# A low-rank gate product on Trainium2: one matmul operand, added up by GpSimd, in the place of two

## The chip, the cores and the metric

The kernel runs on one core of a Trainium2 chip. The core has five engines with queues of their own: PE (TensorE, the matmuls; its weight loads are shown apart as PEld), DVE (VectorE), ACT (ScalarE), POOL (GpSimd) and SP (SyncE, which here issues the DMAs). They meet only at semaphores. The metric is the device time in microseconds, the median of several runs.

## The reference

A decoder trunk of two layers, 256 tokens, model width 1024. Each layer is a mixer (gated linear attention, a recurrent branch, dilated attention, merged by gates) and a mixture of 16 experts. The part that matters here is the decay gate of the linear attention:

```
h = rmsnorm(x, norm1_gain)                       # 256 x 1024
proj = einsum('bsd,de->bse', h, w_in)            # g_low: 16 of its columns
log_alpha = log_sigmoid(einsum('bsr,rk->bsk', g_low, w_gate_up) + b_gate) / 16
cum = cumsum(log_alpha)                          # within chunks of 64 tokens
q_dec, k_inv = q * exp(cum), k * exp(-cum)
```

So `g_low` is the normed state times a 1024 x 16 matrix: the low-rank product of the title.

## The kernel before

The normed state stands transposed in SBUF, 128 partitions by 8 chunks by 256 tokens, in two fp32r parts: `hT_hi`, which ACT copies out of PSUM (L1155), and `hT_lo`, the rest, which DVE subtracts (L1484, function `first_hT_low`, once for each half of each of the two token tiles). Weights come from HBM in units of 2 MB, each cut into four pieces; a piece, too, is split, into `w_hi` (ACT, L1106) and `w_lo` (DVE, L1472, function `split_ahead`). A large product is then three matmuls to a chunk: hi by hi, lo by hi, hi by lo.

The order of a mixer's beginning is written out by hand. PE transposes the normed state (L574), then runs the first projection, of the values, from pieces 0 to 3 (`first_values`, L594), then the low-rank product (L692 to L697), then the projection for q and k from pieces 4 to 7 (`channel_major(J_QK, ...)`, L648). Each use of a piece waits for its `w_lo` (`wait_low`). DVE in the same stretch: the last part of `hT_lo` (`first_hT_low(1, 1)`, L1506), `split_ahead(J_VA, 0)` for the w_lo of pieces not yet done (L1511), a ladder of small dependent instructions on 128x4 tiles for the recurrent branch (L1515 to L1526), and `split_ahead(J_QK, PIECES - 1)` (L1530), which begins with piece 4.

The low-rank weights `low` are plain fp32, 32 columns for each of 8 chunks, in the parameter tile `prm`. Chunk `cc` writes to PSUM partitions 32*(cc % 4) and on, so four chunks go to four column groups of PE; ACT (L1166) takes the result, and `gate_up` (L702) sums the four groups.

GpSimd has one instruction of weight in the whole program: in layer 1 it makes `w_lo` of piece 0 (L1399). The tile `blk(14, 2)`, two blocks of the arena, is used by the norm's squares before the stretch in question and by the linear attention's scores after it.

Of the kernel before, what the change touches and what calls it, by code (L numbers as in the profile page):

```python
# [21 lines left out]
F32 = mybir.dt.float32  # L22
F32R = mybir.dt.float32r
I32 = mybir.dt.int32
ALU = mybir.AluOpType
# [5 lines left out]
T = 256  # L31
NT = T // P
DC = D // P
DEPTH = 2
# [86 lines left out]
def pieces_used(i):  # L121

    return sum(n != last_piece(PLAN[n][0]) for n in range(min(i + 1, len(PLAN) - PIECES)))
# [11 lines left out]
LOW = 32  # L135
# [11 lines left out]
def build(nc, x, positions, const, par, gain1, gain2, w_mix, w_gate, w_up, w_down, out):  # L147
    with ExitStack() as ctx:
# [64 lines left out]
        M0 = ctx.enter_context(nc.psum_tensor("M0", [P, 1024], F32))  # L213
        M1 = ctx.enter_context(nc.psum_tensor("M1", [P, 1024], F32))

        def c(name):
            a, b = CONST[name]
            return cst[:, a:b]

        def q(name):  # L220
            a, b = PAR[name]
            return prm[:, a:b]

        def blk(i, n=1, off=0, width=None):
            a = i * BLK + off
            return arena[:, a:a + (width or n * BLK)]

        def h0(a, b):
            return hn[:, a:b]
# [7 lines left out]


        hT = blk(12, 2).rearrange("p (c t) -> p c t", c=DC)
        lparts = [blk(14, off=P * t, width=P) for t in range(NT)]  # L240
        xn = blk(1, 2).rearrange("p (t d) -> p t d", t=NT)
        rope_tmp = blk(8, width=4 * P).rearrange("p (i r) -> p i r", i=4)
# [59 lines left out]


        hi_ready, lo_ready = Signal("hi_ready", len(PLAN)), Signal("lo_ready", len(PLAN) - 1)
        first_lo = Signal("first_lo", 1)
        piece_used = Signal("piece_used", pieces_used(len(PLAN) - 1))
        br_hi_ready, br_lo_ready = Signal("br_hi_ready", 3), Signal("br_lo_ready", 3)
        mgT_ps = Signal("mgT_ps", 2)
# [2 lines left out]
        norm1_half, hT_lo_half = Signal("norm1_half", NT), Signal("hT_lo_half", NT)  # L311
        taken = [Signal(f"taken{i}", JOBS // 2, BASE) for i in range(2)]
# [82 lines left out]
        def in_layout(i, flat):  # L395

            kind, at = MIXER_UNITS[PLAN[i][1]]
            if kind == "branch":
                return flat.rearrange("p (c n) -> p c n", n=512)
            return flat if kind == "out" or at in TIME_MAJOR else flat.rearrange("p (c n) -> p c n", c=DC)  # L400

        def source(i):

            _, k, n = PLAN[i]
            if MIXER_UNITS[k][0] == "branch":
                view = ring[:, k % MIX_RING, :].rearrange("p (c n) -> p c n", c=WC)
                half, n = n // 2, n % 2
                return view[:, 2 * n:2 * n + 2, half * 512:(half + 1) * 512]
            view = in_layout(i, ring[:, k % MIX_RING, :])
            if len(view.shape) == 2:  # L410
                return view[:, n * PIECE:(n + 1) * PIECE]
            width = view.shape[2] // PIECES
            return view[:, :, n * width:(n + 1) * width]

        def piece_of(parts, i):
            return in_layout(i, parts[:, i % PIECES, :])
# [125 lines left out]
        def _(pe):  # L542
            mm = nc.tensor.matmul
# [13 lines left out]
            start = 0  # L557
            for l in range(DEPTH):
# [68 lines left out]
                def parts_of(i, h_hi, h_lo):  # L627

                    wait_low(pe, l, i)
                    hi, lo = piece_of(w_hi, i), piece_of(w_lo, i)  # L630
                    return (hi, h_hi), (hi, h_lo), (lo, h_hi)
# [57 lines left out]
                if l == 0:  # L689
                    pe.wait_ge(more_consts_in, 16)  # L690
                low = q("low").rearrange("p (c r) -> p c r", c=DC)
                for cc in range(DC):  # L692
                    for k, part in enumerate((hT_hi, hT_lo)):
                        g = cc % 4 * LOW
                        last = mm(M0[g:g + LOW, 512:512 + T], low[:, cc, :], part[:, cc, :].bitcast(F32),
                                  start=cc < 4 and k == 0, stop=cc >= 4 and k == 1, skip_group_check=True)
                last.then_inc(low_ps.sem, 1)  # L697
                channel_major(J_QK, hT_hi, hT_lo)
                pe.wait_ge(low_sb.sem, low_sb.at(l, 1))
# [1 line left out]
                for g in range(2):  # L701
                    last = mm(M0[:, g * T:(g + 1) * T], prm[:, a + g * P:a + (g + 1) * P],  # L702
                              h0(0, T), start=True, stop=True)
# [24 lines left out]
                for g in range(2):  # L728
                    for t in range(NT):
                        for hh in range(2):  # L730
                            cols = slice(g * T + t * P, g * T + (t + 1) * P)
                            last = mm(M1[:, (hh * 4 + g * 2 + t) * P:(hh * 4 + g * 2 + t + 1) * P],
                                      k_inv[hh * DK:(hh + 1) * DK, cols], q_dec[hh * DK:(hh + 1) * DK, cols],
                                      start=True, stop=True)
                last.then_inc(gsc_ps.sem, 1)
                pe.wait_ge(lru_sig.sem, lru_sig.at(l, 2))
                for i in range(4):
                    last = nc.tensor.transpose(M0[:, i * P:(i + 1) * P], k_dec[:, i * P:(i + 1) * P], ident)
# [7 lines left out]
                for n in (0, 2, 1):  # L746
                    b = (n % 2) * CH
                    for g in range(2):
                        col = (512 if n % 2 == 0 else 0) + (n // 2 * 2 + g) * P
                        for hh in range(2):  # L750
                            kd = kdT[b:b + CH, (g * 2 + n // 2) * P + hh * DK:(g * 2 + n // 2) * P + (hh + 1) * DK]
                            vv = va[b:b + CH, (n // 2) * 512 + (2 * g + hh) * DV:(n // 2) * 512 + (2 * g + hh + 1) * DV]
                            last = mm(M0[hh * DK:(hh + 1) * DK, col:col + DV], kd, vv, start=True, stop=True)
# [29 lines left out]
                for b in range(NT * HG):  # L783
                    last = mm(M0[:, b:b + 1], gsq[:, b * P:(b + 1) * P], c("mean"), start=True, stop=True)
# [19 lines left out]
                for i in range(2):  # L804
                    last = mm(M0[:, i * 512:(i + 1) * 512], ones, gsq[:, i * 512:(i + 1) * 512],
                              start=True, stop=True)
# [80 lines left out]
                def out_product(t, cc, parts):  # L887
                    for half in range(2):
                        for k, (w, h) in enumerate(parts):
                            last = mm(slotp[t][:, half * 512:(half + 1) * 512], h[:, cc, t * P:(t + 1) * P],  # L890
                                      w[:, half * 512:(half + 1) * 512], start=cc == k == 0,
                                      stop=cc == DC - 1 and k == 2)
                    return last
# [3 lines left out]
                for cc in range(WC):  # L897
                    parts = parts_of(piece0 + cc, hT_hi, hT_lo)
                    for t in range(NT):
                        if cc == 0:  # L900
                            open_slot(J_OUT + t)
                        last = out_product(t, cc, parts)
# [4 lines left out]
                for t in range(NT):  # L907
                    for cc in range(WC, DC):
                        last = out_product(t, cc, parts_of(piece0 + cc, hT_hi, hT_lo))
# [8 lines left out]
                for t in range(NT):  # L918
                    pe.wait_ge(parts_sb.sem, parts_sb.at(l, t + 1))
                    last = mm(M1[:, 512 + t * NE:512 + (t + 1) * NE], lparts[t], c("fold"), start=True, stop=True)  # L920
# [7 lines left out]
                if l == 0:  # L928
# [4 lines left out]
                   skip_group_check=True).then_inc(rank_ps.sem, 1)  # L933
                mm(M1[:, 512:512 + NE], ones_r[:, :], member[:, 0:NE], start=True, stop=False, skip_group_check=True)
                mm(M1[:, 512:512 + NE], ones_r[:, :], member[:, NE:2 * NE], start=False, stop=True,
                   skip_group_check=True).then_inc(count_ps.sem, 1)
# [139 lines left out]
                start = end  # L1076
# [3 lines left out]
        def _(act):  # L1080
# [6 lines left out]
            for l in range(DEPTH):  # L1087
# [3 lines left out]
                def split_ahead(j, n):  # L1091

                    for i in range(high_parts[0], min(last_piece(j) + n + 1, len(PLAN))):
                        _, k, _ = PLAN[i]
                        slot = k % MIX_RING
                        if k == 0:
                            act.wait_ge(quarter[i], 16 * (l + 1))
                        elif all(PLAN[b][1] != k for b in range(i)):
                            act.wait_ge(mix_loaded[slot], arrivals(slot, l, k // MIX_RING + 1))
                        if i >= PIECES:  # L1100
                            before = i - PIECES
                            if before == last_piece(PLAN[before][0]):
                                act.wait_ge(job_done.sem, job_done.at(l, PLAN[before][0] + 1))
                            else:
                                act.wait_ge(piece_used.sem, piece_used.at(l, pieces_used(before)))
                        A(piece_of(w_hi, i), source(i), ACT.Copy).then_inc(hi_ready.sem, 1)  # L1106
                        high_parts[0] = i + 1
# [286 lines left out]

        @block.gpsimd
        def _(pool):
            for l in range(1, DEPTH):
                pool.wait_ge(hi_ready.sem, hi_ready.at(l, 1))
                nc.gpsimd.tensor_tensor(piece_of(w_lo, 0), source(0), piece_of(w_hi, 0), ALU.subtract)\  # L1399
                    .then_inc(first_lo.sem, 1)  # L1400


        @block.vector
# [650 lines left out]
```

## Time and profile before

| what | value |
|---|---|
| median of 3 runs | 1106.75 us (1106.3 to 1108.09) |
| the profiled execution, its own time | 1105.81 us |
| its span, first to last instruction | 1103.9 us |
| PE busy | 1084.5 us, 98% |
| DVE busy | 570.9 us, 52% |
| ACT busy | 470.3 us, 43% |
| POOL busy | 2.6 us, 5 instructions |
| DMA | 313.15 MB, mean 284 GB/s |

The profiled execution lies 0.94 us under the median, and 1.9 us of it lie outside the span. All times inside the program are counted from the span's start. A row of the timeline gives the start, the length, the engine, the line, the operation, what it writes and reads, and how many instructions are merged; in square brackets how long the engine was idle before, and what ended the idle time. Layer 0 begins at 0, layer 1 at about 551 us. A matmul in plain fp32 leaves two records.

### The profile page before, as it was taken

To read this page: it belongs to the slowest core of one execution; us is meant where nothing else is said; L and a number is where in the kernel's file an instruction comes from. 1 tells how busy PE (TensorE), PEld (TensorE's weight loads), DVE (VectorE), ACT (ScalarE), POOL (GpSimd) and SP (SyncE) were. 2 spreads that over 40 slices of the span, in tenths; PEclk is the share of its full clock that TensorE was granted. 3 is DMA by queue.
4 is the path that set the end of the run, shared out by engine and by line. 5 is a ranking of instruction groups with operands and counts; after the bars stand their busy time and mean duration, and the time that the engine had idled before them with its cause. 6 is when DMAs were issued, how large, how long until landed. Compare 5 with 4: busy or idle time off the path is not lost.

```text
span 1103.9 us, 14485 instructions
## 1 busy us (share of the span) xinstructions
PE 1084.5 (98%) x5868; PEld 752.5 (68%) x5868; DVE 570.9 (52%) x911; ACT 470.3 (43%) x758; POOL 2.6 (0%) x5
## 2 busy tenths in 40 slices
PE   8999999999999999999999999999999999999998
PEld 6998888888886344434479988888888753434433
DVE  6669774656565123223277687745665542313222
ACT  6677666565543001001266857656655410010101
POOL 0000000000000000000000000000000000000000
PEclk9999999999999999999999999999999999999999
DMA  9545544253877999999974354452349789999996
GB/s 379 226 153 189 193 153 153 84 221 153 311 293 311 429 428 429 426 427 427 421 275 182 129 194 153 167 213 87 145 163 368 255 371 430 427 427 426 429 428 275
DMA packets 24243, 313.15 MB, mean 284 GB/s; under 512 B 3184, under 2 KB 3312, under 8 KB 5744
## 3 DMA queue, kind: packets, MB, share of 16 engines
q1 hardware_dynamic: 23904, 312.22, 70.2%
q8 instruction: 47, 0.77, 0.3%
q14 instruction: 20, 0.16, 0.0%
q10 hardware_dynamic: 272, 0.00, 0.0%
HBM read 311.16 MB, written 1.05 MB: 283 GB/s over the span
## 4 chain that ended last, share of the span: by engine, by line
PE 87%; DMA 6%; DVE 4%; ACT 2%; issue 1%; DVEq 0%; SPq 0%; ACTq 0%
PE slot L665 35%; PE M L1013 16%; PE slot L1045 9%; PE slot L648 8%; DMA arena<-in_w_up 6%; PE slot L890 3%; PE slot L955 2%; PE slot L594 2%; PE M L848 1%; PE M L826 1%; PE slot L968 1%; PE M L968 1%; PE M L797 1%; PE M L837 1%; PE M L712 1%
## 5 line engine op out<-in xcount | busy, mean ns | idle before, releaser
L1472 DVE TENSOR_TENSOR w_lo<-ring,w_hi 128x1024 fp32r<-128x1024 f32 x198 | 238.0, 1223 | 145.9 <-ACT w_hi L1106 144.3
L1106 ACT ACTIVATE w_hi<-ring 128x1024 fp32r<-128x1024 f32 x200 | 207.7, 1054 | 96.3 <-PE slot L665 67.8
L665 PE MATMUL slot<-w_hi,hT_hi 128*128 128x512 f32 x480 | 192.0, 400 | 0.0
L665 PE MATMUL slot<-w_lo,hT_hi 128*128 128x512 f32 x480 | 187.2, 390 | 0.0
L665 PE MATMUL slot<-w_hi,hT_lo 128*128 128x512 f32 x480 | 187.0, 389 | 0.0
L1908 DVE TENSOR_TENSOR arena<-arena,M 128x512 f32<-128x512 f32 x16 | 11.0, 688 | 201.5 <-PE M L1013 201.5
L665 PEld LDWEIGHTS slot<-w_lo,hT_hi 128*128 128x128 f32 x480 | 90.1, 188 | 19.3
L665 PEld LDWEIGHTS slot<-w_hi,hT_hi 128*128 128x128 f32 x480 | 90.2, 188 | 18.6 <-issue 0.8
L665 PEld LDWEIGHTS slot<-w_hi,hT_lo 128*128 128x128 f32 x480 | 90.3, 188 | 18.2 <-issue 0.5
L648 PE MATMUL slot<-hT_hi,w_hi 128*128 128x256 f32 x256 | 73.4, 287 | 0.0
L648 PE MATMUL slot<-hT_hi,w_lo 128*128 128x256 f32 x256 | 72.4, 283 | 0.0
L648 PE MATMUL slot<-hT_lo,w_hi 128*128 128x256 f32 x256 | 72.4, 283 | 0.0
L1372 ACT ACTIVATE arena<-M 128x512 f32<-128x512 f32 x16 | 9.6, 599 | 139.7 <-PE M L1013 139.7
L1384 ACT ACTIVATE ys_hi<-slot,arena 128x512 fp32r<-128x512 f32 (+1 forms) x32 | 21.6, 675 | 105.9 <-PE slot L1045 105.9
L1922 DVE SCALAR_TENSOR_TENSOR ys_lo<-slot,arena,ys_hi 128x512 fp32r<-128x512 f32 (+1 forms) x32 | 23.3, 734 | 81.2 <-ACT ys_hi L1384 81.2
L1013 PE MATMUL M<-arena 128*64 128x512 f32 x288 | 64.1, 594 | 0.9 <-DMA arena<-in_w_up 0.9
L1045 PE MATMUL slot<-ring,arena 128*64 128x512 f32 (+1 forms) x288 | 62.6, 583 | 1.4 <-ACT arena L1374 1.4
L1374 ACT ACTIVATE arena<-slot 128x512 f32<-128x512 f32 x16 | 9.6, 600 | 126.5 <-PE slot L1032 126.5
L1013 PE MATMUL M<-ring_down,arena 128*64 128x512 f32 x256 | 56.7, 593 | 0.0
L1013 PE MATMUL M<-ring,arena 128*64 128x512 f32 x224 | 49.8, 592 | 0.0
L648 PEld LDWEIGHTS slot<-hT_hi,w_hi 128*128 128x128 f32 x256 | 49.1, 192 | 0.9 <-issue 0.8
L648 PEld LDWEIGHTS slot<-hT_lo,w_hi 128*128 128x128 f32 x256 | 49.1, 192 | 0.1
(302 smaller groups left out, 1652.1 us busy)
## 6 DMA issues: line engine op xcount, KB each, us to landing
ring<-in_w_mix SPq DMA_DIRECT2D x48, 2048.0 KB, 7.8
ring<-in_w_down SPq DMA_DIRECT2D x18, 2048.0 KB, 19.5
arena<-in_w_gate SPq DMA_DIRECT2D x12, 2048.0 KB, 19.0
ring_down<-in_w_gate SPq DMA_DIRECT2D x12, 2048.0 KB, 20.1
ring<-in_w_up SPq DMA_DIRECT2D x10, 2048.0 KB, 19.8
ring_up<-in_w_up SPq DMA_DIRECT2D x6, 2048.0 KB, 16.5
ring_odd<-in_w_up SPq DMA_DIRECT2D x6, 2048.0 KB, 20.8
arena<-in_w_up SPq DMA_DIRECT2D x6, 2048.0 KB, 22.2
```

The source lines that it names most:

```text
L594: last = mm(o[:, t * 512:(t + 1) * 512], h[:, 2 * n + cc, t * P:(t + 1) * P], w[:, n, cc * 512:(cc + 1) * 512], start=n == cc == k == 0, s ...
L648: last = mm(o[:, (n * tiles + m) * T:(n * tiles + m + 1) * T], w[:, cc, m * P:(m + 1) * P], h[:, cc, :], start=cc == k == 0, stop=cc == ro ...
L665: last = mm(o[:, t * 512:(t + 1) * 512], h[:, 2 * n + cc, t * P:(t + 1) * P], w[:, cc * 512:(cc + 1) * 512], start=n == cc == k == 0, stop ...
L890: last = mm(slotp[t][:, half * 512:(half + 1) * 512], h[:, cc, t * P:(t + 1) * P], w[:, half * 512:(half + 1) * 512], start=cc == k == 0, ...
L955: last = mm(o, part[:, t, cc * P:(cc + 1) * P], sel[:, t, :], start=t == k == 0, stop=t == NT - 1 and k == 1)
L968: last = mm(o[:, half * 512:(half + 1) * 512], selT[:, odd, t * P:(t + 1) * P], part[:, half * 512:(half + 1) * 512], start=k == 0, stop=k ...
L1013: last = mm(M0[i * CAP:(i + 1) * CAP, stage * FF:(stage + 1) * FF], xgT[:, cc, at:at + CAP], wv[:, i, cc % 4 * FF:(cc % 4 + 1) * FF], star ...
L1045: last = mm(o[i * CAP:(i + 1) * CAP, :], hTs[:, f * P + i * CAP:f * P + (i + 1) * CAP], wv[:, i, at + a:at + b], start=f == 0, stop=f == F ...
L1106: A(piece_of(w_hi, i), source(i), ACT.Copy).then_inc(hi_ready.sem, 1)
L1384: A(ys_hi[:, a:b], o, ACT.Copy, scale=gslot[:, odd:odd + 1])\
L1472: v.tensor_tensor(piece_of(w_lo, i), source(i), piece_of(w_hi, i), ALU.subtract)\
L1922: v.scalar_tensor_tensor(out=ys_lo[:, a:b], in0=o, scalar=gslot[:, odd:odd + 1], in1=ys_hi[:, a:b], op0=ALU.mult, op1=ALU.subtract)\
```

## The change

The low-rank product ran over both parts of the state in turn, 16 matmuls to a layer. It now reads one fp32 tile, `hT_both`, the sum of the two, in 8 matmuls. GpSimd makes the sum with one addition of 128x2048 in each layer, after both parts are complete, and PE waits for it (`both_ready`).

```diff
+        hT_both = blk(14, 2).rearrange("p (c t) -> p c t", c=DC)
...
+                pe.wait_ge(both_ready.sem, both_ready.at(l, 1))
                 for cc in range(DC):
-                    for k, part in enumerate((hT_hi, hT_lo)):
-                        g = cc % 4 * LOW
-                        last = mm(M0[g:g + LOW, 512:512 + T], low[:, cc, :], part[:, cc, :].bitcast(F32),
-                                  start=cc < 4 and k == 0, stop=cc >= 4 and k == 1, skip_group_check=True)
+                    g = cc % 4 * LOW
+                    last = mm(M0[g:g + LOW, 512:512 + T], low[:, cc, :], hT_both[:, cc, :],
+                              start=cc < 4, stop=cc >= 4, skip_group_check=True)
...
-            for l in range(1, DEPTH):
-                pool.wait_ge(hi_ready.sem, hi_ready.at(l, 1))
-                nc.gpsimd.tensor_tensor(piece_of(w_lo, 0), source(0), piece_of(w_hi, 0), ALU.subtract)\
-                    .then_inc(first_lo.sem, 1)
+            for l in range(DEPTH):
+                if l:
+                    pool.wait_ge(hi_ready.sem, hi_ready.at(l, 1))
+                    nc.gpsimd.tensor_tensor(piece_of(w_lo, 0), source(0), piece_of(w_hi, 0), ALU.subtract)\
+                        .then_inc(first_lo.sem, 1)
+                for t in range(NT):
+                    pool.wait_ge(hT_lo_half.sem, hT_lo_half.at(l, t + 1))
+                    pool.wait_ge(taken[t].sem, taken[t].at(l, 1))
+                nc.gpsimd.tensor_tensor(hT_both, hT_hi[:, :, :], hT_lo[:, :, :], ALU.add).then_inc(both_ready.sem, 1)
```

On PE, between the values (writing a `slot` of PSUM) and the projection for q and k, the low-rank product (writing `M`) stands like this before, its pairs of rows going on to the sixteenth:

```order
L594 MATMUL slot<-w_hi,hT_lo 128x512
L594 MATMUL slot<-w_lo,hT_hi 128x512
L695 MATMUL M<-hT_hi,prm 32x256 [waits more_consts_in,par_in]
L695 MATMUL M<-hT_lo,prm 32x256
L695 MATMUL M<-hT_hi,prm 32x256
L695 MATMUL M<-hT_lo,prm 32x256
```

And after the change, where all eight share one row:

```order
L595 MATMUL slot<-w_hi,hT_lo 128x512
L595 MATMUL slot<-w_lo,hT_hi 128x512
L696 MATMUL M<-arena,prm 32x256 x8
L649 MATMUL slot<-hT_hi,w_hi 128x256
L649 MATMUL slot<-hT_lo,w_hi 128x256
```

Nothing else on PE is moved; the product has one operand less to run over.

On POOL the whole program before, with its waits, after the start-up:

```order
L1395 UNCONDITIONAL_BRANCH [waits barrier_Pool_Activation_PE_DVE_SP_gather]
L1399 ISA
L1399 TENSOR_TENSOR w_lo<-ring,w_hi 128x1024 [waits hi_ready]
```

And after the change:

```order
L1396 UNCONDITIONAL_BRANCH [waits barrier_Pool_Activation_PE_DVE_SP_gather]
L1406 ISA
L1406 TENSOR_TENSOR arena<-hT_hi,hT_lo 128x2048 [waits hT_lo_half,taken1,taken0]
L1401 TENSOR_TENSOR w_lo<-ring,w_hi 128x1024 [waits hi_ready]
L1406 TENSOR_TENSOR arena<-hT_hi,hT_lo 128x2048 [waits hT_lo_half,taken1,taken0]
```

The two additions stand around the old subtraction. In the program's order each addition comes after the two parts of the state are complete, which is when DVE has done `first_hT_low(1, 1)`.

## Rows read from the trace of the kernel before

**Rows 1.** The page's span and part 1: busy us (share of span) xinstructions.
```profile
span 1103.9 us, 14485 instructions
...
PE 1084.5 (98%) x5868; PEld 752.5 (68%) x5868; DVE 570.9 (52%) x911; ACT 470.3 (43%) x758; POOL 2.6 (0%) x5
```
**Rows 2.** The page's part 4, the chain that ended last, shares by engine.
```profile
PE 87%; DMA 6%; DVE 4%; ACT 2%; issue 1%; DVEq 0%; SPq 0%; ACTq 0%
```
**Rows 3.** That chain in order of time, layer 1's beginning: start us, us, what.
```profile
566.74 4.37 PE slot L594 x18
571.11 1.90 PE M L695 x32
573.01 7.03 PE slot L648 x57
```
**Rows 4.** Busy time by stretch, layer 1's mixer: us, busy (xinstructions) of each engine.
```profile
600.00:840.00 240.00, 240.00 (x1290) 204.56 (x1290) 159.00 (x251) 152.68 (x265) 0.00 (x0) 1.00 0.45 168
```
**Rows 5.** Waits of PE: us in total, times, longest.
```profile
PE M L1013 <- DMA arena<-in_w_up: 0.9, 2, 0.6
```
**Rows 6.** Timeline of PE, layer 0, the values, the low-rank product, q and k.
```profile
20.51 0.39 PE L594 MATMUL slot<-w_hi,hT_hi 128*128 128x512 f32 x1
...
24.68 0.66 PE L695 MATMUL M<-hT_hi,prm 128*32 128x256 f32 x8
25.14 0.64 PE L695 MATMUL M<-hT_lo,prm 128*32 128x256 f32 x8
25.57 0.65 PE L695 MATMUL M<-hT_hi,prm 128*32 128x256 f32 x8
26.00 0.65 PE L695 MATMUL M<-hT_lo,prm 128*32 128x256 f32 x8
26.59 0.39 PE L648 MATMUL slot<-hT_hi,w_hi 128*128 128x256 f32 x1
```
**Rows 7.** Timeline of PE, layer 1, first row of the product and what follows it.
```profile
571.04 0.66 PE L695 MATMUL M<-hT_hi,prm 128*32 128x256 f32 x8
...
572.95 0.39 PE L648 MATMUL slot<-hT_hi,w_hi 128*128 128x256 f32 x1
```
**Rows 8.** Timeline of POOL: its one long instruction.
```profile
552.51 2.38 POOL L1399 TENSOR_TENSOR w_lo<-ring,w_hi 128x1024 fp32r<-128x1024 f32 x1 [552.06 <-ACT w_hi L1106]
```
**Rows 9.** Timeline of DVE beside and behind that instruction.
```profile
552.83 0.69 DVE L1942 TENSOR_TENSOR xs<-xs,slot 128x512 f32<-128x512 f32 x1 [0.23 <-PE slot L980]
...
553.44 1.28 DVE L1942 TENSOR_TENSOR xs<-xs,M 128x512 f32<-128x512 f32 x2
...
554.86 1.42 DVE L1478 SCALAR_TENSOR_TENSOR arena<-xs,small,gain_b 128x512 f32<-128x512 f32 x2
```
**Rows 10.** Timeline of DVE, layer 0, from the last part of hT_lo on.
```profile
14.80 0.69 DVE L1484 TENSOR_TENSOR hT_lo<-slot,hT_hi 128x512 fp32r<-128x512 f32 x1
...
15.49 2.35 DVE L1472 TENSOR_TENSOR w_lo<-ring,w_hi 128x1024 fp32r<-128x1024 f32 x2
17.76 0.17 DVE L1515 TENSOR_SCALAR small<-small 128x4 f32<-128x4 f32 x1
...
18.17 0.16 DVE L1517 TENSOR_TENSOR small<-small 128x4 f32<-128x4 f32 x1
...
20.95 0.17 DVE L1526 TENSOR_SCALAR small<-small 128x4 f32<-128x4 f32 x1
22.24 3.52 DVE L1472 TENSOR_TENSOR w_lo<-ring,w_hi 128x1024 fp32r<-128x1024 f32 x3 [1.12 <-DMA cst<-in_const]
```
**Rows 11.** Timeline of DVE, layer 1, the same stretch.
```profile
564.78 0.68 DVE L1484 TENSOR_TENSOR hT_lo<-slot,hT_hi 128x512 fp32r<-128x512 f32 x1
...
565.47 1.22 DVE L1472 TENSOR_TENSOR w_lo<-ring,w_hi 128x1024 fp32r<-128x1024 f32 x1
...
567.58 0.16 DVE L1517 TENSOR_TENSOR small<-small 128x4 f32<-128x4 f32 x1
...
570.44 3.49 DVE L1472 TENSOR_TENSOR w_lo<-ring,w_hi 128x1024 fp32r<-128x1024 f32 x3
```

More of the change, by code:

```diff
@@ L304, in build @@
         hi_ready, lo_ready = Signal("hi_ready", len(PLAN)), Signal("lo_ready", len(PLAN) - 1)
-        first_lo = Signal("first_lo", 1)
+        first_lo, both_ready = Signal("first_lo", 1), Signal("both_ready", 1)
         piece_used = Signal("piece_used", pieces_used(len(PLAN) - 1))
```

## The prediction, made before the run

> **What bounds the kernel now.** I read the page's busy shares first, then the chain that ended last, then the timelines of PE, DVE and POOL around the low-rank product. PE is busy for 98% of the span, GpSimd for 2.6 us of 1103.9 [rows 1], and PE makes 87% of the chain [rows 2]. The reader is to see there that time cut from PE counts, and that GpSimd has nearly all of its time free. The product itself stands on the chain in layer 1, between the values and the projection for q and k [rows 3]. That stretch of the values begins at 566.74, as DVE's w_lo of piece 3 ends (565.47 + 1.22 = 566.69 [rows 11]), so whatever delays DVE there is on the path as well. Behind it PE works without a gap through the mixer (240.00 us busy in 240.00 [rows 4]), and in the experts its waits for the weights that end the chain come to 0.9 us in all [rows 5]. Loads are issued when engines free their buffers. A shift at the beginning of a mixer therefore reaches the end of the program nearly whole, with either sign.
>
> **What is removed.** In layer 0 the 16 matmuls leave 32 records in four merged rows of 8, with starts at 24.68, 25.14, 25.57 and 26.00, and q and k begin at 26.59 [rows 6]. The steps are 0.46, 0.43, 0.43 and 0.59. Eight matmuls are two of these rows, so I take away the two middle steps: 0.86 us, and 1.05 are left of 1.91. In layer 1 the whole is again 1.91, from 571.04 to 572.95 [rows 7]. If nothing else changed, the two layers would give -1.72 us.
>
> **What is added.** GpSimd adds 128x2048 in each layer. Its one long instruction does 128x1024 with two operands in SBUF in 2.38 us [rows 8]. Twice the columns cost between 2.38 (all of it fixed) and 4.76 (none fixed); I take 4.7, as so long an instruction should be mostly per column. The Trainium skill, "GPSIMD Engine Reference", section "Performance versus the Vector engine", gives 4497 ns for this addition at 2048 columns; by that the sums below would be some 0.2 us lower for each GpSimd instruction that ends late. It starts when DVE has completed the last part of hT_lo: at 15.49 in layer 0 [rows 10] and at 565.46 in layer 1 [rows 11]. Taking 0.08 us for the hop between engines (an estimate), GpSimd would be done at 20.3 and 570.2 to 570.3 if nothing held it. PE asks at 24.68 and 571.04, so the new wait would be over in both layers, with 4.4 us to spare in the first and only some 0.75 in the second. Nothing is queued behind the addition on GpSimd in layer 1; in layer 0 the old subtraction of layer 1 follows, over 500 us later. Behind the waiting matmul on PE stands everything, so a late sum costs its lateness in full.
>
> **The unknown cost: GpSimd beside DVE.** In both layers the first thing DVE does beside the addition is a w_lo subtraction that, like the addition, reads two operands from SBUF (ring and w_hi). The trace has no such pair side by side. Beside GpSimd's 2.38 us (552.51 to 554.89) DVE ran additions with one operand in PSUM, at their usual 0.64 to 0.69 us [rows 9], so these do not mind. The next DVE instruction with both operands in SBUF (xs and gain_b) starts at 554.86, at the very end of GpSimd's span, released by something else. So the rows allow both ends: the two run side by side (the sum is -1.72), or one waits until the other has ended. I take the second, since the nearest row of that kind is one that did not overlap; this is a choice, not a reading, and I keep the first end in the range. The Trainium skill, "SBUF — State Buffer", section "SBUF: two separate sides", states that DVE and GpSimd share a port pair under an exclusive lock, held for the whole instruction, and that a DVE instruction with two SBUF inputs takes part in it; by that rule the sum is the forecast's, without it -1.72. The 0.64 to 0.69 above agree with it, and no row before tests its other half.
>
> **The sum with waiting.** Layer 1: DVE starts its subtraction at 565.47, ahead of GpSimd, and ends it at 566.69; PE gets that piece in time. GpSimd then works from 566.7 to 571.4. DVE's ladder of small instructions reaches its first one with two SBUF operands, L1517, at 567.58; it would stand until 571.4. From L1517 to the w_lo of piece 4 are 570.44 - 567.58 = 2.86 us, so this starts at 574.26, and it needs one of three in 3.49, about 1.23: 575.5. PE has waited to 571.4 for the sum, has finished the product at 572.45, and waits again, for this piece, to 575.5 in place of 572.95: **+2.55 us**. What was 0.86 to be won becomes a wait of 3 us on PE. Later pieces come in time again: one is 24 matmuls of q and k, 24 x 7.03 / 57 = 3.0 us on PE [rows 3], and 1.2 on DVE.
>
> Layer 0: DVE has two subtractions back to back from 15.49 to 17.84, the second already queued. If it keeps the port between them, GpSimd works from 17.84 to 22.5, L1517 (18.17) waits until then, the ladder's remaining 20.95 + 0.17 - 18.17 = 2.95 us end at 25.5, and piece 4 is ready at 26.7. PE, done with the short product at 25.73, starts q and k at 26.75 in place of 26.59: **+0.15 us**. Here the cover was there already, since DVE waited 1.12 us for the constants.
>
> Together **+2.7 us**. On the profiled execution this is 1105.81 + 2.7 = 1108.5; that execution lies 0.94 below the median, and the forecast for the median is 1106.75 + 2.7 = 1109.45, say 1109.5. If the ladder's first step, L1515 with a single operand, is held too, each layer pays up to 17.76 to 18.17, 0.41 us, more; own range 1109.0 to 1110.4.
>
> **Rivals.**
> *Side by side* (no change that can be measured, on the good side). DVE and GpSimd do not hold each other up: -1.72, 1105.0. For it: the PSUM additions of rows 9 ran at full speed. Against it: none of them had two SBUF operands. It decides for itself at GpSimd's length: from about 5.4 us on, PE would wait in layer 1.
> *GpSimd gets in between the two subtractions of layer 0.* It asked first, at 15.57. It works from 16.7 to 21.4, the w_lo of piece 3 comes at 22.6, and PE wants it at 20.51 [rows 6]: 2.1 lost, 0.86 won, +1.25 in place of +0.15. With layer 1 as above +3.8: 1110.6. For it: a waiting engine should be served when the other lets go; against it: DVE starts an instruction before the former has ended (two in 2.35, one in 1.22).
> *GpSimd is first in layer 1 too.* Then DVE's subtraction, on which PE waits at 566.74, ends near 571.5, 4.8 us late; the product saves 0.86 of that: +3.95, and 4.1 to 5.3 in all, 1110.9 to 1112. Against it: DVE starts 0.07 us earlier by rows 11.
> *The change doesn't do what it says*: the eight matmuls might not take half the time, if the four column groups had been kept apart by the two parts. Against it: the four rows are evenly spaced.
>
> **How the numbers follow.** Waiting as summed 0.32, with GpSimd in between in layer 0 0.22, GpSimd first in layer 1 0.06, side by side 0.35, something near no change 0.05. A measurement of this kernel tells about 0.2%, 2.2 us, from no change. Side by side lies 0.5 us inside that: I give 0.09 of it to faster, 0.25 to same, 0.01 to slower. Waiting as summed lies 0.5 outside: 0.08 same, 0.24 slower. In between: 0.02 same, 0.20 slower. First in layer 1: 0.06 slower. The rest: 0.03 same, 0.02 slower. Sums: faster 0.09, same 0.38, slower 0.53. The range goes from the side-by-side case to the in-between one: 1104.7 to 1111.0. Left out are the worst rival, and the tails.
>
> **What would show it.** Right: in layer 1 GpSimd's addition ends near 571.4, DVE has a gap (or a stretched instruction) of near 4 us at L1517's place, and PE waits near 3 us ahead of the first matmul of q and k, released by DVE's w_lo. In layer 0 the same gap on DVE, with q and k at about the old time. The product takes 1.05 us in both. Wrong: GpSimd's addition lies beside a w_lo subtraction of the usual 1.22 us, and the ladder runs on; then the time is 1105. Wrong in size: the addition is much shorter or longer than 4.7, or the w_lo of piece 3 is what PE waits for.

## The result, and the profile after

The changed kernel takes 1111.7 us (median of 6 runs, 1111.07 to 1112.32) against 1106.55 us before: ratio 1.0046, 95% interval 1.0036 to 1.0056. It is slower by 5.15 us, 0.46%. The forecast was slower, 1109.5; the time lies 0.7 us above the range's upper end of 1111.0.

The page of the changed kernel, its span, busy times and chain by engine:

```profile
span 1109.6 us, 14428 instructions
...
PE 1086.2 (98%) x5836; PEld 754.2 (68%) x5836; DVE 578.9 (52%) x911; ACT 470.6 (42%) x758; POOL 13.6 (1%) x7
...
PE 88%; DVE 5%; DMA 3%; ACT 2%; issue 1%; DVEq 0%; SPq 0%; ACTq 0%
```

Against [rows 1] and [rows 2], GpSimd went from 2.6 to 13.6 us of work, DVE from 570.9 to 578.9 at the same 911 instructions, and DVE's part of the chain from 4% to 5%. DVE got no new work, so its old work took longer. GpSimd's timeline, to be read against [rows 8]:

```profile
16.63 5.50 POOL L1406 TENSOR_TENSOR arena<-hT_hi,hT_lo 128x2048 f32<-128x2048 f32 x1 [16.18 <-DVE hT_lo L1490]
554.23 2.38 POOL L1401 TENSOR_TENSOR w_lo<-ring,w_hi 128x1024 fp32r<-128x1024 f32 x1 [532.10 <-ACT w_hi L1107]
567.37 5.54 POOL L1406 TENSOR_TENSOR arena<-hT_hi,hT_lo 128x2048 f32<-128x2048 f32 x1 [10.76 <-DVE hT_lo L1490]
```

The additions show 5.50 and 5.54 us. The old subtraction is as before. DVE's timeline in layer 0, against [rows 10]:

```profile
15.77 0.69 DVE L1490 TENSOR_TENSOR hT_lo<-slot,hT_hi 128x512 fp32r<-128x512 f32 x1
...
16.45 6.76 DVE L1478 TENSOR_TENSOR w_lo<-ring,w_hi 128x1024 fp32r<-128x1024 f32 x2
23.14 0.16 DVE L1521 TENSOR_SCALAR small<-small 128x4 f32<-128x4 f32 x1
...
26.39 3.50 DVE L1478 TENSOR_TENSOR w_lo<-ring,w_hi 128x1024 fp32r<-128x1024 f32 x3
```

and in layer 1, against [rows 11]:

```profile
567.20 1.22 DVE L1478 TENSOR_TENSOR w_lo<-ring,w_hi 128x1024 fp32r<-128x1024 f32 x1
568.90 4.03 DVE L1521 TENSOR_SCALAR small<-small 128x4 f32<-128x4 f32 x1 [0.48 <-ACT small L1163]
572.97 0.18 DVE L1522 RECIPROCAL small<-small 128x4 f32<-128x4 f32 x1
...
576.03 4.62 DVE L1478 TENSOR_TENSOR w_lo<-ring,w_hi 128x1024 fp32r<-128x1024 f32 x4
```

In layer 0 the two subtractions last 6.76 us in place of 2.35, so one of them, the second, stood still for 4.4. In layer 1 the subtraction has its usual 1.22, and a step on a 128x4 tile, L1521 (L1515 before the change), lasts 4.03 us in place of 0.17; it ends at 572.93, GpSimd at 572.91. PE in layer 0, against [rows 6], and in layer 1, against [rows 7]:

```profile
23.27 0.50 PE L595 MATMUL slot<-w_hi,hT_hi 128*128 128x512 f32 x1 [1.59 <-DVE w_lo L1478]
...
27.57 1.07 PE L696 MATMUL M<-arena,prm 128*32 128x256 f32 x16
28.57 0.39 PE L649 MATMUL slot<-hT_hi,w_hi 128*128 128x256 f32 x1
```

```profile
568.47 0.50 PE L595 MATMUL slot<-w_hi,hT_hi 128*128 128x512 f32 x1
...
573.05 1.07 PE L696 MATMUL M<-arena,prm 128*32 128x256 f32 x16 [0.16 <-POOL arena L1406]
577.39 0.35 PE L649 MATMUL slot<-hT_hi,w_hi 128*128 128x256 f32 x1 [3.27 <-DVE w_lo L1478]
...
579.54 0.41 PE L649 MATMUL slot<-hT_hi,w_hi 128*128 128x256 f32 x1
```

The product takes 28.57 - 27.57 = 1.00 us in layer 0, where it took 1.91. But PE waits 1.59 us ahead of it for DVE, 0.16 us for the sum in layer 1, and 3.27 us behind the product for the w_lo of piece 4. The last row shows one thing more: that matmul of 128x256 takes 0.41 us, where the usual is 0.28. Busy times by stretch (PE, PEld, DVE, ACT, POOL, then PE's granted clock, DMA share, GB/s) show why:

```profile
577.00:577.90 0.90, 0.51 (x4) 0.54 (x5) 0.90 (x2) 0.00 (x0) 0.00 (x0) 1.00 0.00 0
577.90:581.50 3.60, 3.60 (x20) 3.60 (x19) 2.76 (x3) 0.00 (x0) 0.00 (x0) 0.53 0.00 0
581.50:590.00 8.50, 8.50 (x73) 8.50 (x73) 3.57 (x3) 3.18 (x3) 0.00 (x0) 1.00 0.68 249
```

From 577.9 to 581.5 the granted clock is 0.53, the lower of its two levels (1.2 in place of 2.4 GHz) for nearly all of that time; up to 577.39 PE had waited 3.27 us. The chain's rows for q and k, of the kernel before and then of the changed one:

```profile
573.01 11.71 PE slot L648 x96
```

```profile
577.39 13.24 PE slot L649 x96
```

The same 96 matmuls last 1.53 us longer by these rows, and 1.47 by the timeline, as the first of the two rows begins 0.06 behind its first matmul (572.95).

The sum takes each difference between like points of the two traces. The changed kernel's profiled execution began 0.97 us late (15.91 against 14.94 for the second group of the values), most of it because x came later: ACT starts on x at 5.79 there, at 5.04 before. Layer 0, q and k from 26.59 to 28.57, less 0.97: **+1.01**. Layer 1, the values' last stretch from 566.74 to 568.47, q and k from 572.95 to 577.39: 4.44 - 1.73 = **+2.71**. The clock behind that: **+1.47**. Together +5.19, where the medians say +5.15. In these two traces not all of it reaches the end: the profiled executions differ by 1111.55 - 1105.81 = 5.74 us, which is 4.77 without the late start. The other 0.4 is made up on the way: PE's waits for the weights of [rows 5] come to 0.5 us in place of 0.9.

### The profile page after: what moved, and what is told of

Same layout as the page of the kernel before. It is cut to its first block, busy times and chain, and to the rows that moved or that the text cites. A ratio compares the mean times of both kernels' runs of the same rounds, so it can differ in the third digit from the quotient of the medians.

```text
span 1109.6 us, 14428 instructions
## 1 busy us (share of the span) xinstructions
PE 1086.2 (98%) x5836; PEld 754.2 (68%) x5836; DVE 578.9 (52%) x911; ACT 470.6 (42%) x758; POOL 13.6 (1%) x7
## 4 chain that ended last, share of the span: by engine, by line
PE 88%; DVE 5%; DMA 3%; ACT 2%; issue 1%; DVEq 0%; SPq 0%; ACTq 0%
PE slot L666 35%; PE M L1014 18%; PE slot L1046 9%; PE slot L649 8%; DMA arena<-in_w_up 3%; PE slot L891 3%; PE slot L956 2%; PE M L849 1%; PE M L827 1%; PE slot L969 1%; PE M L969 1%; DVE w_lo L1478 1%; PE M L798 1%; PE M L838 1%; PE slot L595 1%
## 5 line engine op out<-in xcount | busy, mean ns | idle before, releaser
L1478 DVE TENSOR_TENSOR w_lo<-ring,w_hi 128x1024 fp32r<-128x1024 f32 x198 | 242.3, 1245 | 143.0 <-ACT w_hi L1107 142.6
L649 PEld LDWEIGHTS slot<-hT_hi,w_lo 128*128 128x128 f32 x256 | 49.8, 195 | 0.0
```

The source lines that it names most:

```text
L649: last = mm(o[:, (n * tiles + m) * T:(n * tiles + m + 1) * T], w[:, cc, m * P:(m + 1) * P], h[:, cc, :], start=cc == k == 0, stop=cc == ro ...
L1478: v.tensor_tensor(piece_of(w_lo, i), source(i), piece_of(w_hi, i), ALU.subtract)\
```

## The experiments

The theory after the result: GpSimd's addition reads SBUF, and while it runs it holds up those DVE instructions that use what the two engines share; PE then waits for DVE, not for GpSimd; and behind the longest wait its clock is low for a while. Rivals: PE's wait for the sum is what costs; any GpSimd work holds DVE; the lowered clock has another cause or no price; the place of the addition doesn't matter. Each run has its own runs of the kernel before beside it; differences are taken from their median.

**The product alone** (e1).
```diff
-                pe.wait_ge(both_ready.sem, both_ready.at(l, 1))
...
-                    last = mm(..., low[:, cc, :], hT_both[:, cc, :],
+                    last = mm(..., low[:, cc, :], hT_hi[:, cc, :].bitcast(F32),
...
-                nc.gpsimd.tensor_tensor(hT_both, hT_hi[:, :, :], hT_lo[:, :, :], ALU.add).then_inc(both_ready.sem, 1)
```


> The low-rank product runs over the high part alone, 8 matmuls, with no sum, no GpSimd instruction and no wait (the low part of the state is left out of this product). Theory (the saving on PE is real, the loss is GpSimd standing in DVE's way): the changed kernel's product took 1.00 us where it took 1.91, so -0.9 us in each layer, 1104.7 us. Rival (eight matmuls save nothing that reaches the end): 1106.5.

1104.18 against 1106.23, ratio 0.9981 (0.9972 to 0.9990): -2.05 us. The product's row in layer 0, with 16 records where there were 32 (layer 1 has the same 1.07 us):

```profile
25.11 1.07 PE L695 MATMUL M<-hT_hi,prm 128*32 128x256 f32 x16
```

The saving is real and reaches the end; it is even a little over the two times 0.91.

**The sum made, and not used** (e2).
```diff
-                pe.wait_ge(both_ready.sem, both_ready.at(l, 1))
...
+                    for k, part in enumerate((hT_hi, hT_lo)):
...
                 channel_major(J_QK, hT_hi, hT_lo)
+                pe.wait_ge(both_ready.sem, both_ready.at(l, 1))
```


> GpSimd makes the sum as in the change, but the product runs over both parts as before; PE waits for the sum only behind the projection for q and k, when it is long done. Theory: the loss stays, as DVE is held all the same: layer 0 +1.8 us (w_lo of piece 3 late), layer 1 +2.7 (w_lo of piece 4 late; the old, longer product only fills part of that wait), and up to 1.5 of low clock behind the wait, which is now 2.4 us and not 3.3: 1111.0 to 1112.6. Rival (what costs is PE waiting for the sum): 1106.5.

1111.23 against 1106.23, ratio 1.0046 (1.0032 to 1.0059); five runs from 1110.83 to 1113.03. A loss of the same size is there without PE ever waiting for the sum. DVE, and below it PE ahead of q and k in layer 1:

```profile
569.54 4.04 DVE L1522 TENSOR_SCALAR small<-small 128x4 f32<-128x4 f32 x1 [0.47 <-ACT small L1164]
```

```profile
578.05 0.36 PE L649 MATMUL slot<-hT_hi,w_hi 128*128 128x256 f32 x1 [2.61 <-DVE w_lo L1479]
```

DVE's step again lasts 4.04 us, and PE waits 2.61 us for DVE's w_lo. So the wait that the change wrote down, for the sum, is not what costs. The loss is made up a little differently from the change's: the product keeps its old length, so layer 0 loses 1.9 in place of 1.0 (q and k begin at 28.74, and this execution began 0.23 late), and by the mean granted clock of the executions the median has no lowered stretch in it. The profiled execution is the slowest of the five; it and the next have a mean clock of 0.997 and 0.998 (1113.03 and 1112.34), the other three 0.999 or 1.000 (1110.83 to 1111.23).

**Writing without reading** (e3).
```diff
-                nc.gpsimd.tensor_tensor(hT_both, hT_hi[:, :, :], hT_lo[:, :, :], ALU.add).then_inc(both_ready.sem, 1)
+                nc.gpsimd.memset(hT_both, 0.0).then_inc(both_ready.sem, 1)
```
with the product and the waits as the expectation says.

> In place of the sum GpSimd writes zeros over the same 128x2048 tile, at the same place, and reads nothing; the product runs over the high part alone (the low part is left out), and PE waits for the zeros only behind q and k. Theory that GpSimd's reading of SBUF is what stands in DVE's way: DVE's instructions keep their lengths, 1104.7 us as with the product alone. Rival, that any GpSimd instruction holds DVE for its whole length: DVE's first small step in layer 1, or its second subtraction in layer 0, grows by the length of the memset (1 to 5 us), and the time lies above 1106 if that is over 3 us.

1104.16 against 1106.23, ratio 0.998 (0.9971 to 0.9989), the time of the product alone. GpSimd and DVE:

```profile
15.66 1.81 POOL L1406 MEMSET arena<- 128x2048 f32 x1 [15.21 <-DVE hT_lo L1490]
...
564.80 1.81 POOL L1406 MEMSET arena<- 128x2048 f32 x1 [10.73 <-DVE hT_lo L1490]
```

```profile
15.52 2.35 DVE L1478 TENSOR_TENSOR w_lo<-ring,w_hi 128x1024 fp32r<-128x1024 f32 x2
```

```profile
564.65 1.22 DVE L1478 TENSOR_TENSOR w_lo<-ring,w_hi 128x1024 fp32r<-128x1024 f32 x1
566.34 0.29 DVE L1521 TENSOR_SCALAR small<-small 128x4 f32<-128x4 f32 x1 [0.47 <-ACT small L1163]
```

The subtractions beside a memset of 1.81 us have their usual 2.35 and 1.22. The first small step, which has a single operand, is 0.29 long in place of 0.17 and ends at 566.63, as the memset does at 566.61: by this one row, that kind of instruction is held by a GpSimd instruction that only writes, too. The loss by the memset is nothing, as it is short and the step is not waited for. So what holds the subtractions goes with the addition's reading; a GpSimd instruction that reads a single operand was not run.

**PE kept busy in its wait** (e4).
```diff
+                if l:
+                    pe.wait_ge(taken[1].sem, taken[1].at(l, 1))
+                    stay_busy(13)
                 channel_major(J_QK, hT_hi, hT_lo)
```


> The changed kernel, and in layer 1 PE runs 13 matmuls of 128x128 (about 3.2 us) between the product and q and k, in the time in which it waits for DVE. Theory that 1.5 us of the loss are the lowered clock behind that wait (granted 0.53 from 577.9 to 581.5): no lowered stretch, 1110.2 us. Rival (the clock falls for another reason, or costs nothing): 1111.7.

1110.26 against 1106.23, ratio 1.0036 (1.0022 to 1.0050): +4.03 where the change has +5.15. The fillers and q and k, and the stretch behind:

```profile
573.54 3.17 PE L626 MATMUL slot<-cst 128*128 128x128 f32 x26
576.89 0.36 PE L649 MATMUL slot<-hT_hi,w_hi 128*128 128x256 f32 x1 [0.18 <-DVE w_lo L1481]
```

```profile
577.90:581.50 3.60, 3.60 (x32) 3.60 (x31) 2.56 (x3) 1.06 (x1) 0.00 (x0) 1.00 0.31 59
```

With fillers up to 576.7 there is no lowered clock (32 matmuls in the stretch where the changed kernel did 20), and PE still starts q and k when DVE lets it. The expectation was 1110.2. The clock is a loss of its own, 1.1 to 1.4 us by the two ways of taking the difference (+5.15 to +4.03, or 1111.7 to 1110.26), and 1.47 by the rows of q and k. All six executions of the changed kernel have a mean granted clock of 0.996 to 0.998, all five of e4 have 0.999 or 1.000.

**The addition a little later** (e5).
```diff
+                pool.wait_ge(lo_ready.sem, lo_ready.at(l, 3))
                 nc.gpsimd.tensor_tensor(hT_both, hT_hi[:, :, :], hT_lo[:, :, :], ALU.add).then_inc(both_ready.sem, 1)
```


> The changed kernel, but GpSimd also waits until DVE has made the w_lo of piece 3, so that in layer 0 it can't get in between DVE's two subtractions. Theory: layer 0 goes as the prediction summed it (DVE held at the ladder; q and k about 0.4 us later than before in place of 1.0), layer 1 as in the changed kernel, where GpSimd waited for that piece anyway: 1111.1 us, with both subtractions of layer 0 at 1.2 us each. Rival (the order of the two doesn't matter): 1111.7.

1110.40 against 1106.41, ratio 1.0039 (1.0025 to 1.0053): +3.99, over 1 us better than the change and 0.7 under the expectation. Layer 0, GpSimd, DVE and PE:

```profile
18.35 4.62 POOL L1407 TENSOR_TENSOR arena<-hT_hi,hT_lo 128x2048 f32<-128x2048 f32 x1 [17.90 <-DVE w_lo L1479]
```

```profile
15.82 2.35 DVE L1479 TENSOR_TENSOR w_lo<-ring,w_hi 128x1024 fp32r<-128x1024 f32 x2
18.09 0.16 DVE L1522 TENSOR_SCALAR small<-small 128x4 f32<-128x4 f32 x1
18.29 0.18 DVE L1523 RECIPROCAL small<-small 128x4 f32<-128x4 f32 x1
18.50 4.49 DVE L1524 TENSOR_TENSOR small<-small 128x4 f32<-128x4 f32 x1
```

```profile
27.07 0.36 PE L649 MATMUL slot<-hT_hi,w_hi 128*128 128x256 f32 x1 [0.97 <-DVE w_lo L1479]
```

This is layer 0 as the prediction summed it: subtractions at 2.35, the ladder held at its first step with two operands in SBUF (L1524, which was L1517), for 4.49 us. q and k start at 27.07, 0.48 after the 26.59 of before; this execution began 0.34 late (15.28 against 14.94), so +0.14, where the prediction had +0.15 and the expectation counted 0.4. (The ladder's step with one operand, L1522, was over before GpSimd began, so this run doesn't test it. RECIPROCAL, from 18.29 to 18.47, ran beside the addition at its usual length.) The addition with nothing in its way takes 4.62 us; the 5.50 of the changed kernel hold some 0.9 us of waiting for the first subtraction to end.

**Eight short additions** (e6).
```diff
-                nc.gpsimd.tensor_tensor(hT_both, hT_hi[:, :, :], hT_lo[:, :, :], ALU.add).then_inc(both_ready.sem, 1)
+                for cc in range(DC):
+                    nc.gpsimd.tensor_tensor(hT_both[:, cc, :], hT_hi[:, cc, :], hT_lo[:, cc, :], ALU.add)\
+                        .then_inc(both_ready.sem, 1)
```


> The changed kernel with the sum in eight instructions of 128x256. Theory that DVE is held for one GpSimd instruction at a time: no DVE instruction is longer than its usual time by more than some 0.7 us; in layer 0 the w_lo of piece 3 comes in time; the ladder is held several times over, some 3.5 us in all, so layer 1 still loses 2 to 2.7 us and the clock: 1109.5 to 1111. Rival (held until GpSimd has nothing left to do): as the changed kernel, 1111.7.

1108.31 against 1106.41, ratio 1.0019 (1.0010 to 1.0028): +1.9, less than expected. DVE's ladder in layer 0:

```profile
18.54 0.70 DVE L1523 TENSOR_SCALAR small<-small 128x4 f32<-128x4 f32 x1
19.28 0.18 DVE L1524 RECIPROCAL small<-small 128x4 f32<-128x4 f32 x1
19.49 0.45 DVE L1525 TENSOR_TENSOR small<-small 128x4 f32<-128x4 f32 x1
19.97 0.66 DVE L1526 TENSOR_TENSOR small<-small 128x4 f32<-128x4 f32 x1
20.66 0.67 DVE L1527 TENSOR_SCALAR small<-small 128x4 f32<-128x4 f32 x1
```

Steps of 0.16 or 0.17 become 0.66 to 0.70, one GpSimd instruction each: the two engines take turns. RECIPROCAL keeps its 0.18, and the step behind it, which finds that GpSimd instruction half done, takes 0.45. In the profiled execution PE's waits in layer 1 come to 1.17 us for the sum and 1.68 for piece 4, with the product between them, and q and k last 11.74 us: no lowered clock. But this execution is the fastest of the eleven. Six have a mean granted clock of 1.000 (1107.46 to 1108.31), the other five 0.996 to 0.998 (1108.94 to 1110.89): by this sign the same kernel meets the lower clock in some executions and not in others, and between the medians of the two groups lie 1.3 us. My expectation had counted the clock as lost in all.

**The product in the middle of q and k** (e7).
```diff
-                channel_major(J_QK, hT_hi, hT_lo)
+                channel_major(J_QK, hT_hi, hT_lo, middle=low_product)
...
+                pool.wait_ge(lo_ready.sem, lo_ready.at(l, 4))
+                for n in range(4):
+                    nc.gpsimd.tensor_tensor(hT_both[:, 2 * n:2 * n + 2, :], ..., ALU.add).then_inc(both_ready.sem, 1)
```


> GpSimd makes the sum in four instructions, behind DVE's w_lo of piece 4, and PE runs the product in the middle of q and k; ACT makes the w_hi of piece 7 ahead of its wait for the product. By the theory DVE has 1.7 us to spare in each piece there, so four instructions of 1.1 to 1.2 us hide between its subtractions: -0.9 us in each layer, 1104.7 us, with no new wait of PE. Rival (GpSimd's time is paid wherever it lies): 1108 to 1111.

1109.37 against 1106.41, ratio 1.0028 (1.0019 to 1.0037): the expectation failed. GpSimd and PE in layer 1:

```profile
572.21 7.79 POOL L1410 TENSOR_TENSOR arena<-hT_hi,hT_lo 128x512 f32<-128x512 f32 x4 [16.93 <-DVE w_lo L1483]
```

```profile
572.18 0.36 PE L649 MATMUL slot<-hT_hi,w_hi 128*128 128x256 f32 x1 [0.69 <-DVE w_lo L1483]
...
580.05 1.93 PE L697 MATMUL M<-arena,prm 128*32 128x256 f32 x16 [1.88 <-POOL arena L1410]
...
582.51 0.41 PE L649 MATMUL slot<-hT_hi,w_lo 128*128 128x256 f32 x1
```

Taking turns with the subtractions, the four instructions need 7.79 us for work that takes some 4.6 in one instruction, and the sum comes 1.88 us late in layer 1 (1.03 in layer 0). With the product gone from its place, PE also arrives 0.69 us too early for piece 4. And the clock falls again behind the wait (0.41 us for a matmul of 128x256). The three of the eleven executions with a mean granted clock of 0.999 or 1.000 take 1107.67 to 1108.19, so the waits alone lose, too. I had counted what GpSimd costs DVE, and not what DVE costs GpSimd.

**The product behind q and k** (e8), and **that order alone** (e9). Where e7 left three waits, e8 gives each of them its time: the product comes last in q and k, `gate_up` one piece later, GpSimd starts behind piece 5, and piece 4 is made before the ladder's last five steps.
```diff
+                channel_major(J_QK, hT_hi, hT_lo)
                 low = q("low").rearrange("p (c r) -> p c r", c=DC)
-                pe.wait_ge(both_ready.sem, both_ready.at(l, 1))
+                pe.wait_ge(both_ready.sem, both_ready.at(l, 4))
...
-                channel_major(J_QK, hT_hi, hT_lo)
...
+                channel_major(J_XB, hT_hi, hT_lo, middle=gate_up, after=1)
...
+                pool.wait_ge(lo_ready.sem, lo_ready.at(l, 5))
...
+                split_ahead(J_VA, 1)
...
-                split_ahead(J_QK, PIECES - 1)
+                split_ahead(J_QK, PIECES + 1)
```


> The sum is made in four GpSimd instructions behind DVE's w_lo of piece 5, when the ladder is over; PE runs the product behind q and k, and gate_up behind the first piece of the next projection; DVE makes the w_lo of piece 4 ahead of the last five steps of the ladder, and ACT and DVE split two pieces more before they turn to the gate. Theory: GpSimd then stands only beside subtractions that have time to spare; PE waits neither for the sum nor for piece 4, and keeps the 0.9 us of each layer: 1104.7 us. Rival (the subtractions, stretched by GpSimd, come late for PE, or the gate's chain, now 4 to 5 us later, is waited for): 1106 or more.

> The same new order, with the product over both parts as before the change, no sum and no GpSimd instruction. Theory: the order by itself changes nothing, 1106.5 us, and what the run with the sum gains on it is the product. Rival (the new order gains or loses by itself): outside 1105.8 to 1107.2.

e8: 1104.32 against 1106.44, ratio 0.9979 (0.9970 to 0.9988). e9: 1106.26, ratio 1.0000 (0.9991 to 1.0009). GpSimd, DVE and PE of e8 in layer 1:

```profile
572.00 8.84 POOL L1410 TENSOR_TENSOR arena<-hT_hi,hT_lo 128x512 f32<-128x512 f32 x4 [18.10 <-DVE w_lo L1483]
```

```profile
570.62 9.06 DVE L1483 TENSOR_TENSOR w_lo<-ring,w_hi 128x1024 fp32r<-128x1024 f32 x5
```

```profile
581.65 1.07 PE L697 MATMUL M<-arena,prm 128*32 128x256 f32 x16
```

The sum takes 8.84 us, and five subtractions 9.06 in place of some 5.8; nobody waits for either, as the product's row has no idle time before it. So with GpSimd making the sum, and nothing left out, the kernel is 2.1 us faster than before and 7.3 us (by the two differences, 5.15 + 2.12) faster than the change; by e9 the order alone gives none of that.

## Why the prediction was wrong

**The bound, and what a shift is worth:** right. Nearly all that PE loses or gains at the mixer's beginning reaches the end: of +5.19 in the trace some 4.8, and +5.15 in the medians; for the product alone -2.05, where its rows give twice 0.91.

**The saving:** right. 0.86 us a layer were forecast, 0.91 came (1.91 to 1.00).

**The length of the addition:** right. 4.7 taken, 4.62 measured where nothing was in its way.

**Waiting or side by side:** right in kind. The trace of before could not show it, the text called it a choice, and the end chosen was the one that came: 6.76 us for two subtractions, 4.03 for a step of 0.17. The Trainium skill, "SBUF — State Buffer", section "SBUF: two separate sides", adds that a DVE instruction with two SBUF inputs is at odds only with a GpSimd instruction that reads SBUF; e3 agrees, with the usual 2.35 us for the subtractions beside a memset. It names a two-port mode of DVE as the other case; the step with one operand, 0.29 us in e3, would fit that, but no run here shows its mode.

**Layer 1:** right, 2.55 forecast and 2.71 measured, but the closeness is partly luck. The ladder stood at its first step, one operand or not, which the text had as its margin of 0.41; and GpSimd was done 4.49 us after DVE's subtraction (568.42 to 572.91), not 4.7. That only steps with two operands in SBUF would be held was too narrow.

**Layer 0: the first step that failed.** "If it keeps the port between them" was taken, and DVE did not keep it: GpSimd, asking since the last part of hT_lo, got in between the two subtractions. That cost +1.01 in place of +0.15. It stood as a rival, at +1.25 and 0.22. The step as summed exists: e5 makes it, at +0.14. This miss alone would have stayed inside the range, at 1109.45 + 0.86 = 1110.3.

**The term that was missing.** The sum let PE go on at its old speed behind a wait of 3 us, which it named; what such a wait does to the matmuls behind it stood at nothing, without a reason. The trace shows the lower clock for 3.4 us of q and k there, +1.47; e4 takes the idle time away, and the clock's part goes with it. The trace of before has one wait of that length, for the first constants; no other wait of PE there is over 0.7 us. Behind it PE's rows are slow:

```profile
3.02 4.65 PE L555 MATMUL M<-cst 128*128 128x128 f32 x22 [3.02 <-DMA cst<-in_const]
```

That is 4.65 / 22 = 0.21 us for each record, where the fillers of e4, of the same form, take 3.17 / 26 = 0.12. The profile's clock reads 1.00 in that stretch, so that it was the lower clock is not shown; but the row was a price for a wait of 3 us, and a reason for a wider upper end. With rival and clock the sum would have been 3.8 + 1.5 = +5.3. The upper end of 1111.0 held the one without the other, and the two misses together, 1109.45 + 0.86 + 1.47 = 1111.8, are what put the time above it.

**Which wait:** right. Not the new one for the sum (0.16 us in layer 1, none in layer 0) but DVE's, as e2 shows by paying the loss without it.

## What to carry to other kernels

Work given to an idle GpSimd was not free here, as DVE stood beside it: look at what DVE runs in that stretch and who waits for it, before counting what PE saves. A sum that DVE has to make room for belongs where DVE's results have time to spare, and GpSimd's own time must be counted there with the turns that it gives away (4.6 us became 7.8 to 8.8). And a new wait of PE of some us is to be priced with what it does to the matmuls behind it, not only with its length.

## What the runs showed of the hardware that was not expected

- An instruction of DVE with a single operand, TENSOR_SCALAR on 128x4, is held by GpSimd like one with two (4.03 us for 0.17), also by a memset (0.29 us, to the memset's end, in one row of e3); RECIPROCAL on the same tile is not (0.18 us in e5 and e6, beside a GpSimd addition, between neighbours of 0.45 to 0.70 in e6).
- Between two DVE instructions that follow each other without a gap, a GpSimd instruction that waits gets its turn, and with short instructions the two alternate one by one.
- A GpSimd row's length holds its waiting: 5.50 us in the changed kernel, 4.62 in e5 for the same addition.
- In the profiled executions the lower clock came behind waits of 3.27 us (changed kernel), 3.28 (e5), 2.61 (e2) and 1.88 (e7); not behind 1.17 and 1.68 with a product of 1 us between them (e6), nor behind 0.18 with fillers ahead (e4). In e5 and e7 the first matmuls after the wait were slow already, in the changed kernel and in e2 the clock fell 0.7 and 0.8 us after PE had gone on; there it lasted 3.4 us. The wait alone does not decide it: by the mean granted clock, which doesn't say where it was low, executions of one and the same kernel differ (under 0.999 are two of five of e2, five of eleven of e6, eight of eleven of e7). What decides it stays open here.
